# Feature blocks with two matmuls a weight tile in a two-layer transformer step

## The edit

A weight tile's high part is loaded once and streams the high and the low tokens together (512 columns) into two partial results that stand side by side in a PSUM bank. The low part then streams the high tokens (256 columns) into the second. A block has 256 features instead of 512, from chunks of four rows of tiles of 256 columns, so the number of chunks is the same. ScalarE copies the second partial result to the destination; VectorE adds the first to it and multiplies by `rowR` in place. The first block after a norm keeps 512 features and fills both accumulators (`wide_features`).

```diff
-        xh = at("xh", 64, [P, KT, S], F32R)
-        xl = at("xl", 80, [P, KT, S], F32R)
+        xhl = at("xhl", 64, [P, 2, KT, S], F32R)
+        xh, xl = xhl[:, 0, :, :], xhl[:, 1, :, :]
...
+            def k4(w, kt, cols):
+                def pieces(r):
+                    four = raw[:, r, :].rearrange("p (k n) -> p k n", k=4)
+                    return [(four[:, 2 * j:2 * j + 2, :], w[:, kt + 2 * j:kt + 2 * j + 2, cols]) for j in range(2)]
+                return pieces
...
+            def two_terms(o, wh, wl, ahl, k, first, last):
+                pe.matmul(o.rearrange("p (m n) -> p m n", m=2), wh, ahl[:, :, k, :], start=first, stop=False, skip_group_check=True)
+                return pe.matmul(o[:, S:2 * S], wl, ahl[:, 0, k, :], start=False, stop=last, skip_group_check=True)
+
+            def features(ahl, before=None):
+                for b in range(2):
+                    o = take()
+                    for c in range(KT // 4):
+                        if before:
+                            before(KT // 4 * b + c)
+                        wh, wl = chunk(4)
+                        for k in range(4):
+                            for ct in range(2):
+                                w = slice(ct * P, ct * P + P)
+                                mm = two_terms(o[:, ct * 2 * S:(ct + 1) * 2 * S], wh[:, k, w], wl[:, k, w], ahl, 4 * c + k,
+                                               c == 0 and k == 0, c == KT // 4 - 1 and k == 3)
+                        mm.then_inc(chunk_used, 1)
+
+            def wide_features(ahl, before):
+                o = [take(), take()]
...
+            def second_part(dst):                                   # ScalarE
+                act.wait_ge(chunk_used, n.at())
+                act.activation(dst, acc[bl.n % 2][:, :].rearrange("p (a m n) -> p a m n", a=2, m=2)[:, :, 1, :],
+                               ACT.Copy).then_inc(second_out, 1)
+                bl.n += 1
...
+            def from_rows(dst):                                     # VectorE
+                b = bl.n % 2
+                dve.wait_ge(second_out, so.at(1))
+                so.n += 1
+                own(dve.tensor_tensor(dst, acc[b][:, :].rearrange("p (a m n) -> p a m n", a=2, m=2)[:, :, 0, :], dst, ALU.add))
+                mine()
+                dve.tensor_tensor(dst, dst, by_row([P, 2, S]), ALU.mult).then_inc(acc_free[b], 1)
+                bl.n += 1
...
 def hidden2 on VectorE, w_up
-                    consume(8)
-                dve.wait_ge(chunk_used, n.at())
-                dve.tensor_tensor(gpad[:, :, 2:2 + S], acc[bl.n % 2][:, 0:512]..., by_row([P, 2, S]), ALU.mult).then_inc(g_ready, 1)
-                dve.tensor_tensor(af[:, :, :], acc[bl.n % 2][:, 512:1024]..., by_row([P, 2, S]), ALU.mult).then_inc(acc_free[bl.n % 2], 1)
+                    consume(4)
+                from_rows(gpad[:, :, 2:2 + S])
+                rows_done()
...  (the convolution)
+                if not first:
+                    consume(4)
+                from_rows(af[:, :, :])
```

More of the change, by code:

```diff
@@ L246, in program @@
         lamj = at("lamj", 25, [P, 2, 64])
-        memh = at("memh", 0, [P, KT, S], F32R)
-        meml = at("meml", 16, [P, KT, S], F32R)
+        memhl = at("memhl", 0, [P, 2, KT, S], F32R)
+        memh, meml = memhl[:, 0, :, :], memhl[:, 1, :, :]
         km = at("km", 32, [P, N_MEM_HEADS, S])
@@ L312, in program @@
         mem_in, km_ready, vm_ready, qc_ready = sem("mem_in"), sem("km_ready"), sem("vm_ready"), sem("qc_ready")
-        g_ready, cv_ready, sil2, af_ready, a_hi, a_lo = (sem(n) for n in
-                                                         ("g_ready", "cv_ready", "sil2", "af_ready", "a_hi", "a_lo"))
+        cv_ready, sil2, af_ready, a_hi, a_lo = (sem(n) for n in ("cv_ready", "sil2", "af_ready", "a_hi", "a_lo"))
         rt_pad = sem("rt_pad")
@@ L438, in _ @@
             w_in2 = rows4(I["w_in_2"][0])
-            for c0, blocks in ((0, 3), (2304, 2), (3840, 3)):
-                with sp.Fori(0, blocks) as j:
-                    n.enter(j, 8)
+            for c in range(8):
+                load(k2(w_in2, 2 * c, slice(0, 512)))
+            for c0, first, end in ((0, 1, 3), (2304, 0, 2), (3840, 0, 3)):
+                with sp.Fori(first, end) as j:
+                    n.enter(j, 8, first)
                     for c in range(8):
-                        load(k2(w_in2, 2 * c, bass.ds(j * 512 + c0, 512)))
-                    n.leave(blocks)
+                        load(k4(w_in2, c % 4 * 4, bass.ds(j * 512 + (c0 + c // 4 * 256), 256)))
+                    n.leave(end - first)
             for ca, cb in ((1536, 1792), (2048, 5376), (3328, 3584), (5632, 5888)):
@@ L452, in _ @@
             w_ckv = rows4(I["w_ckv_2"][0])
[L453 to L457, removed]
+            for c in range(8):
+                load(k4(w_ckv, c % 4 * 4, slice(c // 4 * 256, c // 4 * 256 + 256)))
+            for c in range(8):
+                load(k2(w_ckv, 2 * c, slice(512, 1024)))
             w_cq = rows4(I["w_cq_2"][0])
             for c in range(8):
-                load(k2(w_cq, 2 * c, slice(0, 512)))
+                load(k4(w_cq, c % 4 * 4, slice(c // 4 * 256, c // 4 * 256 + 256)))
             w_co = rows4(I["w_co_2"][0])
@@ L465, in _ @@
             w_up = rows4(I["w_up_2"][0])
-            with sp.Fori(0, FF_T // 2) as j:
-                n.enter(j, 8)
+            for c in range(8):
+                load(two(w_up, slice(0, 256), w_up, slice(D_FF, D_FF + 256), 2 * c))
+            with sp.Fori(1, FF_T // 2) as j:
+                n.enter(j, 8, 1)
                 for c in range(8):
-                    load(two(w_up, bass.ds(j * 256, 256), w_up, bass.ds(j * 256 + D_FF, 256), 2 * c))
-                n.leave(FF_T // 2)
+                    load(k4(w_up, c % 4 * 4, bass.ds(j * 256 + c // 4 * D_FF, 256)))
+                n.leave(FF_T // 2 - 1)
             w_dn = rows4(I["w_down_2"][0])
@@ L610, in take, with chunk @@
                 return acc[b]
-            def chunk():
+            def chunk(k=2):
                 pe.wait_ge(lo_ready, n.at(1))
@@ L616, in chunk @@
                 n.n += 1
-                return tuple(w[:, s, :].rearrange("p (k n) -> p k n", k=2) for w in (whi, wlo))
-            def features(ah_, al_, before=None):
-                o = take()
+                return tuple(w[:, s, :].rearrange("p (k n) -> p k n", k=k) for w in (whi, wlo))
+            def two_terms(o, wh, wl, ahl, k, first, last):
[16 more added lines that the diff above has]
+                o = [take(), take()]
                 for c in range(KT // 2):
-                    if before:
-                        before(c)
+                    before(c)
                     wh, wl = chunk()
@@ L628, in features @@
                             w = slice(ct * P, ct * P + P)
-                            mm = three(o[:, ct * S:(ct + 1) * S], wh[:, k, w], wl[:, k, w], ah_[:, 2 * c + k, :],
-                                       al_[:, 2 * c + k, :], c == 0 and k == 0 and ct % 2 == 0, c == KT // 2 - 1 and k == 1, True)
+                            mm = two_terms(o[ct // 2][:, ct % 2 * 2 * S:(ct % 2 + 1) * 2 * S], wh[:, k, w], wl[:, k, w], ahl, 2 * c + k,
+                                           c == 0 and k == 0, c == KT // 2 - 1 and k == 1)
                     mm.then_inc(chunk_used, 1)
@@ L784, in _ @@
                 n.enter(j, 16)
-                bl.enter(j, 2)
+                bl.enter(j, 4)
                 for _ in range(2):
-                    features(xh, xl)
+                    features(xhl)
                 n.leave(2)
@@ L1016, in _ @@
                 bl.leave(1)
-            features(xh, xl, leading(h, added_before()))
-            features(xh, xl)
+            wide_features(xhl, leading(h, added_before()))
+            features(xhl)
             with pe.Fori(1, 4) as j:
                 n.enter(j, 16, 1)
-                bl.enter(j, 2, 1)
+                bl.enter(j, 4, 1)
                 for _ in range(2):
-                    features(xh, xl)
+                    features(xhl)
                 n.leave(3)
@@ L1064, in _ @@
             pe.wait_ge(n_lo, 8 * norms.n)
-            features(memh, meml, beside(h, added_before()))
+            features(memhl, beside(h, added_before()))
             def h_rows(c):
@@ L1219, in _ @@
             consume(4)
+            second_part(rxp[:, 0:2, 4:4 + S])
+            second_part(rxp[:, 2:4, 4:4 + S])
             act.wait_ge(lam_y, 1)
@@ L1227, in _ @@
             act.activation(f_hi[:, :], f_raw[:, :], ACT.Copy).then_inc(f_z, 1)
-            consume(8)
[L1229 to L1234, removed]
+            for c in (4, 6):
+                consume(4)
+                second_part(rxp[:, c:c + 2, 4:4 + S])
+            for b in range(4):
+                consume(4)
+                second_part(gel[:, 2 * b:2 * b + 2, :])
+                act.wait_ge(acc_free[(bl.n - 1) % 2], (bl.n - 1) // 2 + 1)
```

(103 more changed lines are left out.)

23 lines of the change are left out of this document (8 added, 15 removed).

## The program it belongs to

```python
# first layer: projections of the normed x (recurrence, gate, q and k, v), second layer:
h = rms_norm_2(x, g_mix[l])
qa, ka, va, qb, kb, vb, qc, kc, vc = jnp.split(h @ w_in[l], cuts, axis=-1)
...
def conv_glu_ffn(h, w_up, conv_w, conv_b, w_down):
    gu = h @ w_up                       # 2048 -> 2 x 5632
    g, u = jnp.split(gu, 2, axis=-1)
    g = lax.conv_general_dilated(g, conv_w[:, None, :].astype(g.dtype), ...) + conv_b
    return (jax.nn.silu(g) * u) @ w_down
```

## Baseline

| | |
|---|---|
| median of 3 runs (lowest, highest) | 2459.91 us (2454.24, 2460.08) |
| span of the profiled execution | 2452.2 us |
| TensorE matmul busy | 2294.4 us, 94% |
| TensorE weight load busy (beside the matmuls) | 1867.6 us, 76% |
| VectorE busy | 1246.8 us, 51% |
| ScalarE busy | 898.4 us, 37% |
| DMA | 519.51 MB, mean 212 GB/s |
| chain that ended last, TensorE's share | 82% |

### One profiled run, no edit

The page is one execution under the profiler, slowest core; times in us unless marked ns, Lnnn a source line. Parts: engine busy times, 40 slices in busy tenths (PEclk is TensorE's granted clock), DMA queues, the critical chain, the costliest instruction groups (busy, mean ns, idle before and its releaser), DMA issues.

```text
span 2452.2 us, 38509 instructions
## 1 busy us (share of the span) xinstructions
PE 2294.4 (94%) x15027; PEld 1867.6 (76%) x15027; DVE 1246.8 (51%) x1661; ACT 898.4 (37%) x1189; POOL 33.9 (1%) x34
## 2 busy tenths in 40 slices
PE   9999788899999999899999869989999999989997
PEld 9998577544444444488998747979999999988886
DVE  7587746322222222555445457556665665664443
ACT  5454344211111111354333355445343343333332
POOL 1000001100000000000000000000000000000000
PEclk9999999899999999899999989999999999999999
DMA  9565355599999999566556505545655555556663
GB/s 304 162 180 143 94 156 176 212 384 352 365 361 384 360 349 357 199 195 224 184 183 189 163 9 155 177 141 156 185 184 180 181 185 181 180 179 192 195 192 126
DMA packets 268532, 519.51 MB, mean 212 GB/s; under 512 B 24032, under 2 KB 130560, under 8 KB 259456
## 3 DMA queue, kind: packets, MB, share of 16 engines
q1 hardware_dynamic: 265504, 505.51, 61.3%
q0 software_dynamic: 2912, 12.38, 1.5%
HBM read 515.67 MB, written 5.27 MB: 212 GB/s over the span
## 4 chain that ended last, share of the span: by engine, by line
PE 82%; DVE 8%; DMA 4%; ACT 3%; issue 1%; SPq 1%; DVEq 0%; ACTq 0%
PE acc L601 63%; PE acc L942 5%; PE ps L920 4%; PE tp L871 4%; DMA mw<-in_w_expert_up 4%; DVE rst L1778 1%; PE tp L883 1%; ACT xg L1322 1%; PE tp L658 1%; DVE h L1943 1%; SPq L404 1%; DVE e L1636 1%; DVE sneg L1613 1%; PE tp L884 1%; DVE wlo L1490 1%
## 5 line engine op out<-in xcount | busy, mean ns | idle before, releaser
L1490 DVE TENSOR_TENSOR wlo<-raw,whi 128x1024 fp32r<-128x1024 f32 x572 | 676.6, 1221 | 288.2 <-ACT whi L1119 283.9
L1119 ACT ACTIVATE whi<-raw 128x1024 fp32r<-128x1024 f32 x572 | 586.0, 1055 | 514.1 <-DMA raw<-in_w_in 200.5
L601 PE MATMUL acc<-xh,whi 128*128 128x256 f32 x2496 | 708.8, 284 | 7.8 <-DVE xl L1546 5.4
L601 PE MATMUL acc<-xl,whi 128*128 128x256 f32 x2496 | 707.0, 283 | 0.0
L601 PE MATMUL acc<-xh,wlo 128*128 128x256 f32 x2496 | 707.0, 283 | 0.0
L601 PEld LDWEIGHTS acc<-xh,whi 128*128 128x128 f32 x2496 | 479.8, 192 | 9.5 <-DVE xl L1546 5.8
L601 PEld LDWEIGHTS acc<-xl,whi 128*128 128x128 f32 x2496 | 479.9, 192 | 0.1
L601 PEld LDWEIGHTS acc<-xh,wlo 128*128 128x128 f32 x2496 | 479.8, 192 | 0.0
L601 PE MATMUL acc<-whi,xh 128*128 128x512 f32 x624 | 252.2, 404 | 13.2 <-DVE wlo L1490 10.0
L601 PE MATMUL acc<-whi,xl 128*128 128x512 f32 x624 | 246.2, 395 | 0.0
L601 PE MATMUL acc<-wlo,xh 128*128 128x512 f32 x624 | 245.9, 394 | 0.0
(11 more groups left out here) (347 smaller groups left out, 1896.0 us busy)
## 6 DMA issues: line engine op xcount, KB each, us to landing
raw<-in_w_in SPq DMA_DIRECT2D x352, 256.0 KB, 3.0
raw<-in_w_up SPq DMA_DIRECT2D x352, 256.0 KB, 2.9
mw<-in_w_expert_gate SPq DMA_DIRECT2D x128, 512.0 KB, 8.0
mw<-in_w_expert_up SPq DMA_DIRECT2D x128, 512.0 KB, 9.5
mw<-in_w_expert_down SPq DMA_DIRECT2D x64, 1024.0 KB, 11.4
raw<-in_w_down SPq DMA_DIRECT2D x176, 256.0 KB, 3.2
raw<-in_w_out SPq DMA_DIRECT2D x128, 256.0 KB, 3.1
raw<-in_w_ple_gate SPq DMA_DIRECT2D x64, 256.0 KB, 3.2
```

Source lines behind the costliest of these rows:

```text
L601: mm = pe.matmul(o, lhsT, rhs, start=first and j == 0, stop=last and j == 2, skip_group_check=True)
L1119: act.activation(whi[:, m % RING, :], raw[:, m % RING, :], ACT.Copy).then_inc(hi_ready, 1)
L1490: dve.tensor_tensor(wlo[:, m % RING, :], raw[:, m % RING, :], whi[:, m % RING, :], ALU.subtract).then_inc(lo_ready, 1)
```

## Measured

The kernel needs nearly the same time, 0.4% less.

| | before | after |
|---|---|---|
| median of 14 runs (lowest, highest) | 2461.13 us (2454.24, 2465.67) | 2453.6 us (2442.8, 2459.58) |
| ratio, 95% interval | | 0.996 (0.9948 to 0.9971) |
| span of the profiled execution | 2452.2 us | 2457.8 us |
| mean granted clock of its span | 0.981 | 0.975 |

By the ratio the change makes the kernel about 10 us faster (0.4% of 2461), where 28 us were forecast; the two medians lie 7.5 us apart.

The account below looks back on a forecast made before the run. The prediction took TensorE to set the pace where the change acts. Its terms, 33 us from tiles, minus 7 behind wide blocks, plus 3 at w_up's end, minus 1 at other stage ends, gave 28 us less: 2432 us, range 2421 to 2446.

Parts of the forecast that it names:

- the price of a weight tile: Feature blocks: a weight tile goes from 358.8 to 345.8 ns, priced from matmuls of 256 and 512 columns.
- What bounds the kernel: Where the change acts, TensorE sets the pace: busy for all of 100 us in w_up, at full granted clock.
- a matmul has a fixed part: TensorE's matmuls in w_up and w_down: about 13 ns of each do not depend on its columns.
- The term of 13 ns a tile: Feature blocks: 13 ns less per weight tile, for 40 blocks of 64 tiles 33 us, all on the path.
- The cost behind the three wide blocks: After the three wide blocks the next block waits for copy, add and scale: about 2.4 us each, 7 us in all.
- The small terms: Stage ends: some 3 us back at the end of w_up, 1 us lost at others in the sum.
- The end of w_up: At w_up's end some 3 us come back, as the last gate half's convolution runs beside the last half block.
- Other stage ends: Ends of stages other than w_up lose 1 or 2 us; the sum takes 1 us.
- The rival on the slower side: At some 77 half blocks TensorE waits about 1 us each for late conversions, giving about 2509 us; slower has chance 0.07.

## Afterwards

### Why the prediction was wrong in size

**The direction held; the size did not.** The forecast was 28 us less and 2432 us, with 2421 us to 2446 us as its range. Measured were 2453.6 us, about 10 us less by the ratio, so 18 us are missing. The main cause is the price of a weight tile: the forecast let it gain 13 ns, 33 us over 2560 tiles. It took 353.4 ns instead of 360.0 ns in most of the profiled execution, a gain of 6.6 ns, which is about 17 us if all tiles run so; up to 16 us are missing there. The second cause is the first block after each of three norms, which fills both accumulators. These three cost about 12 us where 7 were forecast. Together that is about 20 us; both are estimates.

**What bounds the kernel: right.** In w_up TensorE was busy for all of a 400 us stretch before and after, at the full clock of 2.4 GHz, with VectorE busy for 281 us of it after the change and ScalarE for 180 us. That one column costs the same and a matmul has a fixed part was right too, in rows of equal matmuls: the matmul of 256 columns starts its successor after 120 ns and that of 512 columns after 227 ns, so 13 ns are fixed.

**The term of 13 ns a tile was mis-sized.** The forecast priced a mixed sequence, long, short, long, short, with the paces of two uniform ones. The mix has a rhythm of its own, in two forms that hold through a stage: 230 + 117 ns, or three pairs of 232 + 118, 241 + 120 and 236 + 113 ns. The first gives the forecast 13.3 ns a tile (346.7 ns), the second only 6.6 (353.4 ns). With the high and low tokens side by side in memory, 400 us of w_up held 2309 matmuls in one kernel and 2266 in another, so the layout does not choose.

Ordering the matmuls in twos, two long and two short, gave 348.3 ns in every stage, and with the three blocks behind a norm in their old form (three matmuls a tile, into one accumulator) the kernel took 2436.02 us, 24 us under the kernel before. Ordering them in eights gave 349.2 ns, again in every stage. In five traces with alternating matmuls the slow rhythm held 25 of 37 uninterrupted stretches, among them the second layer's q and k in all five; in the two traces with grouped matmuls it held none. So the alternation of a long and a short matmul is what lets the slow rhythm in. What picks the rhythm when a stage starts stays open; nothing found in the profile differs between the two but the starts.

Part of the gain in the whole time is not shown either: against the kernel before, the old form of the three blocks gave a ratio of 0.9917 and the order by two on top of it 0.9907, 2.5 us, where the paces promised 10. The changed kernel's 14 times lie in two groups, 2442.8 to 2447.6 us and 2453.6 to 2459.6 us. w_up's 1408 tiles at 6.7 ns would part them by 9 us; that is argued, not shown, as the starts are known of one of the 14 alone.

The Trainium skill, in "TensorE: Matmul & The Clock Gate", section "Back-to-back issue gap", gives N / 2.4 + 2.5 ns for an isolated matmul of N columns from start to start at full clock. It also says that in streams with weight loads both operations set the spacing. This case measures N / 2.4 + 13.3 ns for fp32r matmuls of 256 and 512 columns with a weight load each. By the page's formula, as an estimate, a tile would have gained 2.5 ns; 6.6 or 13.3 were measured, and the measurement decides.

**The cost behind the three wide blocks was seen, and set too low.** The block after a norm fills both accumulators, and TensorE then waits until VectorE has read one out. The forecast was 2.4 us each, 7 us in all. Two of the waits were 2.2 us, close to it. The first was 7.7 us, since VectorE had a chain of some twenty small operations on 128x8 elements between the block's end and the read-out. Before the change that chain was covered, as TensorE went on in the other accumulator; a block that fills both lays it open. With the read-out put ahead of that chain, and nothing else changed, the wait fell to 1.5 us, and one of 3.3 us for converted weights appeared. Two further costs were left out. Taking both accumulators before the norm delays two of the blocks by 1.6 us each. And TensorE's granted clock fell to its 1.2 GHz level at two of the three waits. At the first it was there for about 10 us, of which the last 6, with matmuls running at 644 instead of 347 ns a pair, cost about 3 us; at the last for 3.4 us, which by the same two paces is 1.6 us. With the three blocks put back to three matmuls in one accumulator, and nothing else, the kernel took 2442.7 us, 20 us under the kernel before instead of 10. So the new form of the three blocks lost about 10 us against the old one, although it saves the 1 us of their third matmul: 12 us in all, with the clock.

On the clock the Trainium skill says on the same page, in "Part 1: The HAM clock gate", that "the default state is throttled, and activity releases the throttle". The trace agrees in direction: a mean clock of 0.76 from 41 to 62 us, in and behind a wait of 7.7 us, and 1.00 in the undisturbed stages. Behind one of the two waits of 2.2 us it stayed at 1.00 as well.

**The small terms.** The end of w_up gained 2.1 us (wait of 6.6, now 4.5 us) where 3 were forecast: close. Other stage ends lost more than the 1 us forecast. The first layer's gates before q and k took 12.3 instead of 10.4 us, and the step from the last cross-attention projection to its attention 2.4 instead of 1.6 us. All that lies outside the feature stages took 1521.0 us of the profiled execution instead of 1513.6, and still 1519.2 with the three blocks in their old form. The forecast had it 2 us shorter. Part of this is the clock, as the execution before had a mean of 0.981 and the two others 0.975 and 0.979; how much of it the change causes stays open.

**The rival on the slower side did not happen.** ScalarE and VectorE stopping at the end of every half block was feared to cost 1 us at each of 77 half blocks. From the wait behind w_up's first block to the end of w_up, over 470 us, TensorE never waited, as the forecast said.

### What to carry to other kernels

A sum of paces is a price only for sequences like those in which the paces were read: where long and short matmuls alternate, count matmuls in a stretch of the new order, and try them in twos if the count falls short. When a block is made to fill all accumulators, everything that its reader does between the block's end and the read-out becomes exposed, and clock that is lost behind the wait can come on top. Put such a form where the reader has nothing else queued, or keep one accumulator free there.

### What the runs showed of the hardware

- An alternation of fp32r matmuls of 512 and 256 columns, each with its own weight load, ran at 346.7 or 353.4 ns a pair, fixed through up to 476 us of a stage without any wait, and with either layout of the moving operand. In the kernel before, three equal matmuls took 360.0 ns in every stage.
- Ordered by two the pair took 348.3 ns and ordered by eight 349.2 ns, in every stage of one trace each.
- A moving operand of two runs of 256 columns that lie 16 KB apart cost nothing that shows: 346.7 ns a pair in the first layer's q and k with the old form of the three blocks, the same as with 512 columns side by side in w_up.
- In the wait of 7.7 us in the changed kernel the granted clock fell to half and stayed there for 10 us, the last 6 of them with matmuls running. Of the two waits of 2.2 us in front of feature matmuls, the one in w_up was followed by 3.4 us at half clock, the one in the second layer's q and k by none.
